# Routing the first expert group ahead of the rest, with row normalisation in halves and a reordered mixer, in a two-block transformer kernel on one NeuronCore

**Profile.** One profiled execution on the slowest core, in us unless ns is written; L12 is line 12 of the kernel. 1 busy time (PEld: TensorE's weight loads), 2 busy tenths in 40 slices (PEclk: granted clock), 3 DMA queues, 4 the chain that ended last, 5 costly groups with the idle time before them and its releaser, 6 DMA issues.

```text
span 2325.2 us, 27876 instructions
## 1 busy us (share of the span) xinstructions
PE 2174.2 (94%) x10964; PEld 1330.0 (57%) x10964; DVE 1084.5 (47%) x2084; ACT 383.1 (16%) x912; POOL 53.7 (2%) x97
## 2 busy tenths in 40 slices
PE   8999999999999999999999999999999998777777
PEld 7875558854886555885476544444446654333333
DVE  6665647655666664766432433333333443222222
ACT  2211232102210133110210300000002320000001
POOL 1200000000100000000000000000000000000000
PEclk9999999999999999999999999999999999989888
DMA  9552426534844243553583599999999289999998
GB/s 333 186 196 91 158 77 200 196 135 145 261 149 159 91 163 103 182 205 113 171 304 138 200 416 427 432 431 432 429 417 357 113 336 432 427 431 432 433 425 330
DMA packets 180761, 619.38 MB, mean 266 GB/s; under 512 B 12285, under 2 KB 117574, under 8 KB 160438
## 3 DMA queue, kind: packets, MB, share of 16 engines
q1 hardware_dynamic: 173600, 610.24, 67.3%
q0 software_dynamic: 1600, 5.06, 0.7%
q10 hardware_dynamic: 5462, 2.72, 0.4%
HBM read 616.94 MB, written 1.05 MB: 266 GB/s over the span
## 4 chain that ended last, share of the span: by engine, by line
PE 72%; DMA 24%; DVE 1%; issue 1%; SPq 1%; ACT 0%; DVEq 0%; POOL 0%; ACTq 0%
DMA ring<-expert_parts 23%; PE PS L2981 22%; PE PS L3069 11%; PE PS L1976 7%; PE PS L1863 4%; PE PS L3169 3%; PE PS L1923 3%; PE PS L3127 3%; PE PS L3307 2%; PE PS L1939 1%; PE PS L2011 1%; PE PS L3154 1%; PE PS L935 1%; PE PS L1392 1%; PE PS L2994 1%
## 5 line engine op out<-in xcount | busy, mean ns | idle before, releaser
L1976 PE MATMUL PS<-ring,arena 128*32 128x512 f32 x1856 | 244.5, 675 | 108.2 <-DMA ring<-expert_parts 108.2
L2981 PE MATMUL PS<-ring,xT 128*128 128x256 f32 x1056 | 243.3, 380 | 1.0 <-issue 1.0
L2981 PEld LDWEIGHTS PS<-ring,xT 128*128 128x128 f32 x1056 | 200.7, 191 | 30.8 <-issue 3.7
L1923 PE MATMUL PS<-arena,xn 128*128 128x128 f32 x1280 | 203.2, 297 | 13.6 <-DVE h L1754 13.2
L1976 PEld LDWEIGHTS PS<-ring,arena 128*32 128x32 f32 x1856 | 64.6, 122 | 263.1 <-issue 241.7
L1923 PEld LDWEIGHTS PS<-arena,xn 128*128 128x128 f32 x1280 | 164.0, 189 | 67.2 <-issue 36.4
L1761 DVE TENSOR_TENSOR arena<-PS,small 128x512 f32<-128x512 f32 x60 | 41.5, 692 | 269.7 <-PE PS L1923 269.7
L2981 PE MATMUL PS<-arena,xn 128*128 128x256 f32 x704 | 165.8, 379 | 0.0
L3069 PE MATMUL PS<-ring,arena 128*128 128x512 f32 x352 | 162.8, 592 | 0.0
L2981 PEld LDWEIGHTS PS<-arena,xn 128*128 128x128 f32 x704 | 130.6, 190 | 16.1
L1939 PE MATMUL PS<-arena 128*128 128x512 f32 (+1 forms) x300 | 138.4, 603 | 0.0
(11 more groups left out here) (444 smaller groups left out, 2829.2 us busy)
## 6 DMA issues: line engine op xcount, KB each, us to landing
ring<-expert_parts SPq DMA_DIRECT2D x65, 4096.0 KB, 23.5
ring<-ffn_gate_up SPq DMA_DIRECT2D x88, 1024.0 KB, 10.0
ring<-expert_parts SPq DMA_DIRECT2D x57, 1024.0 KB, 16.5
ring<-ffn_down SPq DMA_DIRECT2D x44, 1024.0 KB, 7.2
ring<-w_in SPq DMA_DIRECT2D x16, 768.0 KB, 6.0
ring<-conv_w_in SPq DMA_DIRECT2D x12, 1024.0 KB, 10.7
arena<-expert_parts SPq DMA_DIRECT2D x12, 1024.0 KB, 15.4
ring<-first_parts SPq DMA_DIRECT2D x6, 2048.0 KB, 7.8
```

Source lines behind the costliest of these rows:

```text
L1923: last = mm(PS[:, bank, at * P:(at + 1) * P], lhsT=xn[0:w, t, k * P:(k + 1) * P], rhs=onehot[0:w, t, :], start=t == 0, stop=t == nt - 1)
L1976: last = mm(PS[BLK * j:BLK * (j + 1), 2, :], lhsT=xgT[:, k, j * BLK:(j + 1) * BLK], rhs=w, start=k == 0, stop=k == KD - 1)
L2981: last = mm(out, lhsT=a[:, k, :], rhs=b[:, 256 * k:256 * (k + 1)], start=k == 0, stop=k == 3)
```

**Old kernel.**

| what | value |
|---|---|
| runs | 2323.79, 2324.59, 2325.55 us, median 2324.59 us |
| the profiled execution | 2327.04 us, its span 2325.2 us |
| mean granted clock of TensorE | 0.979 |
| busy PE | 2174.2 us (94%) |
| busy weight loads of PE | 1330.0 us (57%) |
| busy DVE, ACT, POOL | 1084.5 us (47%), 383.1 us (16%), 53.7 us (2%) |
| DMA | 619.38 MB, mean 266 GB/s |
| chain of waits that ended last | PE 72%, DMA 24% |

**Computes.**

```python
def hier_moe(hn, w_grp, w_exp, w_gate, w_up, w_down):
    g_logits = (xf @ w_grp)                       # 8 groups of 8 experts
    grp = jnp.argmax(g_logits, axis=-1)           # one group for each row
    e_in = jnp.einsum('ng,nge->ne', jax.nn.one_hot(grp, N_GROUPS), e_logits)
    top_p, top_i = lax.top_k(jax.nn.softmax(e_in, axis=-1), TOP_K_IN_GROUP)   # two experts
    gate = p_g * top_p / jnp.sum(top_p, axis=-1, keepdims=True)
    ...
    hh = jax.nn.silu(xb @ w_gate[e]) * (xb @ w_up[e])      # for each expert's rows
    return hh @ w_down[e]
```

**Change tried.** Four parts, with the lines of the kernel after.

- **Routing.** A new function `first_places` finds, for the four experts of group 0 alone, which rows pick them: it compares each one's logit with the eight of its group and counts those ahead of it; a row picks it if fewer than two are ahead and its group is the first. Small products of PE (L1933, L1935) give the ranks, and one comparison for each tile writes `onehot`. The whole former routing comes behind it, and the gathered pairs 0 to 3 are placed inside it. PE's order becomes warm(2), the small products, warm(1), select(1, LOW), gate_up(0, 0), select(1, HIGH), the former rank products (now the function `ranks`), gate_up(0, 1), the product for the extra blocks, select(2, LOW).
- **Normalised rows.** ACT writes the rows of the two full tiles in halves of the depth (four of 128x512), and PE waits for each half by itself. In MoE0 POOL normalises the 16 meta rows in one multiplication of 16x1024, into a tile that it has set to zero, so that select and the turn of the weights use 128 rows where they used 16.
- **Semaphores.** `ends_cleared` becomes `pool_wrote`, with two counts more.
- **Mixer.** In steps 1 and 2 scores and attend go over both key heads in turn and over half of the queries, so that one matmul uses one half of PE and the next the other. attend writes 256 columns where it wrote 512, and there are twice as many of its matmuls.

The diff, cut to its core:

```diff
+        lower = take(1484, [GROUP, 8])
+        ahead = take(2252, [3, GROUP, 16])
+        beaten, picked, picked_rank = [take(2444 + 12 * i, [3, GROUP]) for i in range(3)]
+        in_first = [arena[:, 2480 + 4 * i:2483 + 4 * i] for i in range(2)]
...
-            for r in range(28, 31):
+            nc.gpsimd.memset(xn[:, 2, :], 0.0).then_inc(S.pool_wrote, 1)
+            for r in range(28, 30):
                 rstd(r, 3)
-            nc.gpsimd.memset(val[:, 2, :], 0.0).then_inc(S.ends_cleared, 1)
+            pool.wait_ge(S.rstd_ready, 30)
+            nc.gpsimd.tensor_scalar(xn[0:META, 2, :].rearrange("p (k c) -> p k c", k=KD),
+                                    h[0:META, 2, :].rearrange("p (c k) -> p k c", k=KD), rs[0:META, 2:3], None,
+                                    ALU.mult).then_inc(S.pool_wrote, 1)
+            rstd(30, 3)
+            nc.gpsimd.memset(val[:, 2, :], 0.0).then_inc(S.pool_wrote, 1)
...
-            for t in range(nt):
-                w = META if t == 2 else P
-                last = a_.activation(xn[0:w, t, :].rearrange("p (k c) -> p k c", k=KD),
-                                     h[0:w, t, :].rearrange("p (c k) -> p k c", k=KD), ACT.Copy, scale=rs[0:w, t:t + 1])
-            last.then_inc(S.xn2_ready, 1)
-            act.wait_ge(S.vec_step, 4 * i + 1)
+            for ks in (slice(0, KD // 2), slice(KD // 2, KD)):
+                for t in range(2):
+                    last = a_.activation(xn[:, t, :].rearrange("p (k c) -> p k c", k=KD)[:, ks],
+                                         h[:, t, :].rearrange("p (c k) -> p k c", k=KD)[:, ks], ACT.Copy, scale=rs[:, t:t + 1])
+                last.then_inc(S.xn2_ready, 1)
+            act.wait_ge(S.vec_step, 5 * i + 2)
...
+            def first_places():
+
+                others = logit[:, :, NG:NG + 8].unsqueeze(2).to_broadcast([P, nt, GROUP, 8])
+                v_.tensor_copy(beaten[:, 0:nt], logit[:, :, NG:NG + GROUP])
+                v_.tensor_reduce(r1_[0], gl8, AX.X, ALU.max)
+                settle()
+                own = beaten[:, 0:nt].unsqueeze(3).to_broadcast([P, nt, GROUP, 8])
+                v_.tensor_tensor(ahead[:, 0:nt, :, 8:16], others, own, ALU.is_equal)
+                v_.tensor_tensor(ahead[:, 0:nt, :, 0:8], others, own, ALU.is_gt)
+                v_.tensor_tensor(in_first[0][:, 0:nt], logit[:, :, 0], r1_[0], ALU.is_equal)
+                settle()
+                v_.tensor_tensor(ahead[:, 0:nt, :, 8:16], ahead[:, 0:nt, :, 8:16],
+                                 lower.unsqueeze(1).to_broadcast([P, nt, GROUP, 8]), ALU.mult)
+                v_.tensor_tensor(in_first[1][:, 0:nt], in_first[0][:, 0:nt], cst("valid")[:, 0:nt], ALU.mult)
+                settle()
+                v_.tensor_reduce(beaten[:, 0:nt], ahead[:, 0:nt], AX.X, ALU.add)
+                settle()
+                v_.scalar_tensor_tensor(picked[:, 0:nt], beaten[:, 0:nt], float(TOPK),
+                                        in_first[1][:, 0:nt].unsqueeze(2).to_broadcast([P, nt, GROUP]),
+                                        ALU.is_lt, ALU.mult).then_inc(S.vec_step, 1)
+                settle()
+                dve.wait_ge(S.pe_step, 5 * i + 2)
+                v_.scalar_tensor_tensor(picked_rank[:, 0:nt], PS[:, 6, 0:nt * GROUP].rearrange("p (t e) -> p t e", t=nt), 1.0,
+                                        picked[:, 0:nt], ALU.add, ALU.mult)
+                settle()
                 for t in range(nt):
-                    v_.tensor_scalar(oh1[:, t, :], iota, pos[:, t:t + 1], None, ALU.is_equal)
-                settle()
-                for t in range(nt):
-                    last = v_.scalar_tensor_tensor(onehot[:, t, :], iota, pos[:, 3 + t:4 + t], oh1[:, t, :],
-                                                   ALU.is_equal, ALU.add)
-                    if apart or t == nt - 1:
-                        last.then_inc(M[i].onehot_ready, 1)
-
-            dve.wait_ge(S.pe_step, 4 * i + 1)
+                    v_.tensor_tensor(onehot[:, t, :].rearrange("p (e r) -> p e r", e=GROUP),
+                                     iota[:, 1:BLK + 1].unsqueeze(1).to_broadcast([P, GROUP, BLK]),
+                                     picked_rank[:, t, :].unsqueeze(2).to_broadcast([P, GROUP, BLK]),
+                                     ALU.is_equal).then_inc(M[i].onehot_ready, 1)
...
+            first_places()
             first_of(r8_[3], gl8, r1_[0], r8_[0], r1_[1])
             v_.tensor_tensor(r8_[1], gl8, b8(r1_[0]), ALU.subtract).then_inc(S.vec_step, 1)
             settle()
+            gathered_pair(0)
...
             last.then_inc(S.vec_step, 1)
+            gathered_pair(2)
             settle()
 
             v_.tensor_tensor(tab_, e12_, first_slot.unsqueeze(1).unsqueeze(1).to_broadcast([P, 2, nt, NE]), ALU.mult)
             settle()
             v_.tensor_reduce(slot_, tab_, AX.X, ALU.add)
-            settle()
-
-            rank = PS[:, 6, 0:nt * NE].rearrange("p (t e) -> p t e", t=nt).unsqueeze(1).to_broadcast([P, 2, nt, NE])
-            dve.wait_ge(S.pe_step, 4 * i + 2)
+            gathered_pair(3)
...
-            settle()
-            v_.tensor_scalar(over_, rank_, float(BLK), float(BLK * MAX_BLOCKS), ALU.is_ge, ALU.mult)
-            v_.tensor_tensor(pos_, rank_, slot_, ALU.add)
-            settle()
-            v_.tensor_tensor(pos_, pos_, over_, ALU.add)
-            settle()
-            first_selection(True)
...
             dve.sem_inc(M[i].added, 1 + nt)
+            v_.tensor_tensor(pos_, rank_, slot_, ALU.add)
+            v_.tensor_scalar(over_, rank_, float(BLK), float(BLK * MAX_BLOCKS), ALU.is_ge, ALU.mult)
+            settle()
+            v_.tensor_tensor(pos_, pos_, over_, ALU.add)
+            settle()
             weights()
...
-            warm(6)
-            pe.wait_ge(S.vec_step, 4 * i + 3)
-            for a in range(2):
-                mm(PS[:, 6, 0:nt * NE], lhsT=cst("before"), rhs=e12[:, a, 0:nt, :], start=a == 0, stop=False, skip_group_check=True)
+            warm(2)
+            pe.wait_ge(S.vec_step, 5 * i + 1)
+            mm(PS[:, 6, 0:nt * GROUP], lhsT=cst("before"), rhs=picked[:, 0:nt, :], start=True, stop=False, skip_group_check=True)
             for t in range(nt - 1):
+                last = mm(PS[:, 6, (t + 1) * GROUP:nt * GROUP], lhsT=cst("ones"), rhs=picked[:, 0:nt - 1 - t, :],
+                          start=False, stop=t == nt - 2, skip_group_check=True)
+            last.then_inc(S.pe_step, 1)
+            warm(1)
...
+            def ranks():
+
+                pe.wait_ge(S.vec_step, 5 * i + 4)
                 for a in range(2):
...
-                        w = META if t == 2 else P
                         bank, at = (PAIR_BANK[k // 2], k % 2) if first else (k // HALF, k % HALF)
-                        last = mm(PS[:, bank, at * P:(at + 1) * P], lhsT=xn[0:w, t, k * P:(k + 1) * P],
-                                  rhs=onehot[0:w, t, :], start=t == 0, stop=t == nt - 1)
+                        last = mm(PS[:, bank, at * P:(at + 1) * P], lhsT=xn[:, t, k * P:(k + 1) * P],
+                                  rhs=onehot[:, t, :], start=t == 0, stop=t == nt - 1)
                     if k % HALF == HALF - 1 or first and k % 2:
                         last.then_inc(M[i].selected, 1)
             LOW, HIGH = range(HALF), range(HALF, KD)
-            pe.wait_ge(S.xn2_ready, i + 1)
+            pe.wait_ge(S.xn2_ready, 2 * i + 1)
...
                 gate_up(0, 0, 0)
-                select(1, HIGH[:1], True)
-                pe.wait_ge(S.vec_step, 4 * i + 4)
+                pe.wait_ge(S.xn2_ready, 2 * i + 2)
+                select(1, HIGH, True)
+                ranks()
+                gate_up(0, 1, 0)
+                pe.wait_ge(S.vec_step, 5 * i + 5)
                 mm(PS[:, 7, 0:32], lhsT=cst("ones")[0:NE, :], rhs=cmpe[0:NE, :], start=True, stop=True).then_inc(S.pe_step, 1)
-                select(1, HIGH[1:], True)
-                gate_up(0, 1, 0)
...
-                        g, j = (n % 2, n // 2) if i == 0 else (i - 1, n)
+                        g, j = n % 2, n // 2 + 2 * max(i - 1, 0)
                         r = slice(64 * g, 64 * g + 64)
-                        at = 4 * g + j if i == 0 else j
+                        at = 4 * g + j if i == 0 else 2 * g + n // 2
...
-                    for g in (range(2) if i == 0 else (i - 1,)):
-                        for c in range(1 if i == 0 else 2):
-                            rhs = pT_[0][:, 4 * g:4 * g + 4, :] if i == 0 else pT_[i][:, :, c, :]
-                            last = mm(PS[64 * g:64 * g + 64, 3 if i == 0 else 4, :],
-                                      lhsT=z[:, c, 1152 + g * HD:1152 + (g + 1) * HD], rhs=rhs,
+                    for c in range(1 if i == 0 else 2):
+                        for g in range(2):
+                            rhs = pT_[0][:, 4 * g:4 * g + 4, :] if i == 0 else pT_[i][:, 2 * g:2 * g + 2, c, :]
```

(53 more changed lines are left out.)

47 lines of the change are left out of this document (21 added, 26 removed).

**Effect.** The kernel needs nearly the same time, 0.13% more.

| | us |
|---|---|
| before, median of 22 runs | 2324.09 (2321.85 to 2326.64) |
| after, median of 22 runs | 2326.77 (2325.19 to 2328.74) |
| ratio | 1.0013, interval 1.0007 to 1.0019 |
| profiled execution after | 2328.24, span 2326.4 |

The change costs 2.7 us, 0.13%: clear of the noise of 22 runs, but within the bound of 0.2% and so no change by it. The median lies 0.1 us from the forecast. The rows tell how much of that was earned.

What follows compares the result with a forecast made beforehand. Both mixtures were taken as bound by weight loads at about 429 GB/s. MoE0 +1.4, MoE1 +2.9 and mixer -2.0 made +2.3 on 2327.04, or 2329.3; less 2.45 for the median, 2326.9 us, range 2314.5 to 2331.0.

Steps and rivals of the forecast that it cites:

- What sets the end: Both MoE mixtures run at their weights' speed; each end goes with the single 4 MB load that down(0, 0) releases.
- the hole: MoE0's nearly idle DMA stretch, 1317 to 1321 us, moves behind the eight 1 MB loads: about 5 us from 1338.
- PE's idle stretch and the clock: MoE0, ahead of select(2, LOW): PE idles some 8 us, its clock likely falls to 0.50, adding 2.0 us.
- DVE's rest: MoE0, from the ranks to the second group's onehot: 18.5 us less 5.1 leaves 13.4 us.
- MoE0: the step that failed: In MoE0 down(0, 0), and with it the 4 MB load and the mixture's end, comes 1.4 us later.
- The rival: POOL's meta multiplication in MoE0 takes 5.9 us and delays select(1, LOW) by 2.4 us, total 2329.3 us; chance 0.12.
- Padding: In MoE0, 128 rows instead of 16 save 1.3 us in select(2, LOW) and 0.3 in the rest.
- The price of the rival: Rival that padding saves nothing: MoE0's select stays at 4.2 us, sum 1.6 us higher, 2328.5 us; chance 0.08.
- MoE1: Second mixture: routing 1.5 us later plus 2.0 for the clock, less 0.6 slack before the single load, +2.9 us.
- Mixer: Scores and attend alternating between PE's halves gain 1.0 us a layer over two layers, -2.0 us.
- The sum: Whole kernel: 1.4 + 2.9 - 2.0 = +2.3 us on the profiled execution, forecast 2326.9 us, counted as the same.

Runs made afterwards that it cites:

- held loads: The changed kernel with SP holding back the 1 MB loads behind gate_up(0, 0) until DVE has the list of extra blocks; 2326.36 us.
- early down: The changed kernel with the first group's hidden values, their turn and down(0, 0) put ahead of select(2, LOW) on PE; 2316.16 us.
- meta rows on ACT: The changed kernel with the 16 meta rows normalised by ACT again and no multiplication on POOL; 2325.34 us.
- short rows: The changed kernel with 16 rows instead of 128 for the meta tile in select and the turn of the weights; 2334.88 us.

**Why the prediction was right, and where it was lucky.**

- **What sets the end.** Right, and shown by the held loads and the early down: the mixtures follow the single load, and the hole moved behind the eight loads. It is 7.3 us in MoE0 where 5 were said. In the run with the early down the load and the end of MoE0 moved together, by 6.8 and 6.6 us.
- **PE's idle stretch and the clock.** Said 8 us and 2.0 us; 7.98 and 4.94 - 2.94 = 2.0.
- **DVE's rest.** Said 13.4 us from the ranks to the second `onehot`; 1317.69 to 1330.83 are 13.1.
- **MoE0: the step that failed.** The term was +1.4; the single load came 3.0 us later after the logits (1340.90 - 1300.57 against 1339.89 - 1302.61). The way from the logits to select(1, LOW) was too short in the prediction: it had POOL's multiplication at nothing and the clock at its full level. `first_places`, costed at 2.0 us (its large steps have 96 elements for all tiles together, not for each), was not the mistake: with the meta rows on ACT select starts 3.5 us after the logits (1303.81 - 1300.30), close to the 3.7 of the prediction, and the load's delay is 1.1. With POOL it was 4.7 in the run with held loads (1305.07 - 1300.42) and 5.5 in the kernel after, in which warm and select(1, LOW) also ran slower (1.97 and 3.69; 1.10 and 2.84 there). So POOL's direct share is 1.1 us. What is left goes with the clock, which was granted at 0.50 while that select ran. It fell there in four of the six profiles with POOL's multiplication (3.69 us in the kernel after, 4.22 in early down, 4.47 in the change without its mixer, and 5.00 with short rows; 2.84 in the other two) and in neither of the two without. PE idled 1.37 us ahead of the small products with it and 0.24 without it; that this wait brings the fall was not tried apart.
- **POOL.** The rival had the multiplication at 5.9 us, ahead of select; it took 3.84, ended ahead of `onehot`, and hurt through DVE instead. There the Trainium skill, "SBUF — State Buffer", section "Who interferes with whom", was right in kind: L1667 has both operands in SBUF, L1663, with one in PSUM, was not held up. In size the trace differs: the page blocks for the whole of the other instruction, but DVE went on at 1302.69, while POOL's record runs to 1304.40; such records are rough, and which is right was not tried.
- **Padding.** The price of the rival, 1.6 us, counted select(2, LOW) and what follows it. Two more selects of 24 pieces stand ahead of the ranks, and the sum has them at 2.9 us too, so by the prediction's own rows the padding was worth some 2.6 us more. The short rows cost 7.5.
- **MoE1.** Said +2.9. The load came 3.3 us later after the logits (1909.48 - 1877.11 against 1905.09 - 1876.03); part of it went into slack, as said: SP's issues near the end of the mixture come 2.6 us later after them (2291.13 - 1877.11 against 2287.49 - 1876.03).
- **Mixer.** Said -2.0, measured -2.4 alone.
- **The sum.** Routing and rows +5.2 for +4.3, mixer -2.4 for -2.0. By the medians both terms were too small, and the misses offset each other; the intervals of both hold the forecasts as well. In the profiles MoE0 takes 3.1 us more from its logits to those of MoE1 (1877.11 - 1300.57 against 1876.03 - 1302.61), where +1.4 was said. That the forecast is within 0.1 us is luck: the difference came out at +2.7 for +2.3, and the three runs it was counted from have a median 0.5 us above that of the 22.

**What to carry to other kernels.**

Find the transfer that ends a hole and the instruction that releases it; a stage that starts its first product earlier gains nothing if that release comes later. Where an edit leaves an engine idle ahead of such a release, put the releasing work into the gap: here that was worth 11 us, where the earlier routing without it cost 5 (mixer aside). Price a step moved to POOL by what runs on DVE beside it, too.

**What the runs showed of the hardware.**

- After 8 us of idling PE's clock was granted at 0.50. In the kernel after it was 1.00 again from 1336; in the one execution profiled with 16-row pieces it was 0.50 through 1344, and why is open.
- PE waited 1.37 us ahead of the small products in six profiles; in four of them the clock fell to 0.50 soon after, while select(1, LOW) ran.
- A piece of 16 rows among full ones costs 0.28 us at full clock, a full one 0.122. The Trainium skill, "TensorEngine Tiling (Array Packing)", section "Key Properties", says that a change of tiling mode drains TensorE; the rows agree in direction, and whether that is the cause was not tried apart.
- A step of DVE with both operands in SBUF took 1.40 us beside POOL's multiplication and 0.26 without it.
- Scores and attend in steps 1 and 2 take 1.13 and 1.08 us where they go from one half of PE to the other from matmul to matmul; attend took 1.93 in one half.
